# Eight product tiles of each group added by VectorE straight from PSUM, in place of a ScalarE copy and a GpSimd add

## The chip, the cores and the metric

The kernel runs on one core of a Trainium2 chip. The metric is the time of one execution on the device in microseconds, the median of several runs. A core has five engines: TensorE (PE; its weight loads are listed as PEld), VectorE (DVE), ScalarE (ACT), GpSimd (POOL) and SyncE (SP), which here only issues transfers. Each works through its own list of instructions in order, and semaphores hold an instruction until others are done. TensorE writes its results to PSUM, eight banks of 128 x 512 float32.

## What is computed

One layer of a streaming encoder with a convolution half and a retention half, and a feed-forward block, for 1024 prompt frames and 64 frames of a running stream. The change lies in the feed-forward block:

```
f = jnp.square(jax.nn.relu(rmsnorm(h, norm_ffn_w) @ w_up)) @ w_down
return h + f, new_hist, new_state.astype(h.dtype)
```

`w_up` is 1024 x 4096 and `w_down` 4096 x 1024. The outputs are float32.

## The kernel before

The first 450 us or so are projections, retention and the output projection. Then the 4096 columns of the feed-forward block are worked in 16 groups of 256. A group has an **up phase** (the group's columns of `w_up` against all frames, then relu and square) and a **down phase** (the squares against the group's rows of `w_down`, added into `h`, which lies in SBUF).

Both phases use Strassen's scheme in its form with seven products (P1, P2, P6, P5, P7, P4, P3, in this order in the down phase). So besides the blocks A11, A12, A21, A22 of the first factor and B11, B12, B21, B22 of the second there are sums S1 to S4 and T1 to T4. Every float32 factor is **split** into a high and a low part: ScalarE copies the high part (`w_hi_part`, `f_hi`, `d_hi`), VectorE subtracts it from the whole for the low one (`w_lo_part` at L1423 for the weights of the up phase, `f_low` at L1462 for the first factor of the down phase, `d_low` at L1450 for the second). A product is then three matmuls (L1769 to L1771). The up phase of a group is a direct part, the products P1, P2, P6, P5, P7, P3, P4, and a second direct part.

In the down phase each product has four tiles of 128 x 512, `(p, 0)` to `(p, 3)`, each in its own bank. Some products go to two outputs: a product that is not in `FRESH` adds onto the bank of an earlier one, and each tile is added into `h` as its bank stands. For P1, P2, P5, P7 and P4 VectorE adds the bank to `h` (`add`, L1469); `DVE_ADDS` lists these twenty tiles in order. For P6 and P3 ScalarE copies the bank to SBUF (`copy_out`, L911) and GpSimd adds the copy to `h` (`add`, L1700); `COPIES` lists these eight. The two sample tiles are added by VectorE at L1473. TensorE may go on in a bank only when the add or the copy of its last content is done.

All lists are written out by hand. VectorE's list of a down phase (`down_group`) has in this order: the adds of P1, the sample adds, the split of S1, P2's adds, the split of S3, P5's first add, the split of A22, P5's second, P7's adds, the split of S4, P5's last two, and P4's adds with the splits of the next group's A11 and A12 between them. The next up phase (`up_group`) starts with the splits of S2 and S1, then `sample_relu` (L1484 and L1486, which make the first sample part), S3's split and `c_sum` (L1492), the sum that completes C11. ScalarE in the up phase takes the relu of the direct part, the high part of the sample part (f1), that of B11, and then the tap copy (L944), which saves the content of P1's bank before TensorE adds P6 onto it; up product P6 waits for that copy.

GpSimd's list of a group (`group`): T1, T3, T2, T4 (L1707 to L1714) from the loaded blocks of `w_down`, sums S3 and S4 of the first factor in three steps (L1716 to L1723), P6's adds, sums s3, s2, s4, s1 of the next group's `w_up` blocks (L1731 to L1739), P3's adds. SyncE loads the next group's blocks as soon as a product of the down phase has freed their place; B22 comes last, behind P3's last tile.

The tiles of P6 and P3 are copied here, into places of the factors that are free by then:

```
def copy_out(g, p, q):
    act.wait_ge(prod_done, NPROD * g + n_prod(p, q))
    if p == P3 and q < 2:
        act.wait_ge(pool_add, NCOPY * g + n_pool(P6, q))
    act.activation(tmp(p, q), bank_of(p, q)[:, :], ACT.Copy).then_inc(act_copy, 1)
```

## Time and profile before

| | us |
|---|---|
| median of 3 runs | 1273.74 |
| lowest, highest | 1271.61, 1273.97 |
| the profiled execution | 1271.24 |
| its span in the trace | 1269.5 |
| TensorE busy | 1205.7 (95% of the span) |
| VectorE busy | 899.5 (71%) |
| ScalarE busy | 590.9 (47%) |
| GpSimd busy | 463.1 (36%) |

Busy time of TensorE is modelled and matmuls overlap, so 95% doesn't mean that it runs at its peak. The shares are means over the whole span; a group of the feed-forward block takes 47.40 us, and 15 of them follow each other with a down phase like the one described; the sixteenth ends in final tiles of another form. Line numbers (L1469) are those of the kernel before. In the timeline rows the first number is the start in us from the span's start, the second the length, and a bracket at the end gives the idle time of the engine ahead of it and what ended it. A row with "x4" is four instructions in a row.

### The profile page before, as it was taken

How to read it: one execution, taken by the hardware profiler on the slowest of the kernel's cores; microseconds unless marked ns; L12 is line 12 of the kernel's file. 1: busy time of each engine (PE TensorE's matmuls, PEld its weight loads, DVE VectorE, ACT ScalarE, POOL GpSimd, SP SyncE). 2: the span in 40 equal slices, each digit the busy share in tenths (PEclk: the TensorE clock that was granted, in tenths of full speed). 3: DMA queues.
4: the chain of work that ended last, by engine and by line, in shares of the span. 5: the costliest groups of instructions: out<-in, count | busy, mean ns of one | idle time of the engine just before them, and what ended most of it. 6: DMA issues, size and time to landing. Idle time of an engine off the chain costs nothing.

```text
span 1269.5 us, 21094 instructions
## 1 busy us (share of the span) xinstructions
PE 1205.7 (95%) x6491; PEld 1086.4 (86%) x6491; DVE 899.5 (71%) x1656; ACT 590.9 (47%) x1248; POOL 463.1 (36%) x327
## 2 busy tenths in 40 slices
PE   8999999999999999889899899899899899899898
PEld 6899999999998889787787787797797797797786
DVE  5355665666656363778779779779779779779777
ACT  6424334243334333644554554554554554554556
POOL 0000000000000164365476476476476476476442
PEclk9999999999999999899999999999999999999999
DMA  7001111111114422302102102102102102102103
GB/s 261 22 26 47 42 39 35 54 38 37 52 52 157 142 67 88 128 17 67 36 30 66 40 26 66 46 20 66 50 17 66 50 17 66 50 17 66 53 31 141
DMA packets 92287, 75.82 MB, mean 60 GB/s; under 512 B 9672, under 2 KB 75728, under 8 KB 92256
## 3 DMA queue, kind: packets, MB, share of 16 engines
q1 hardware_dynamic: 92112, 75.18, 18.8%
q8 instruction: 16, 0.26, 0.1%
q10 hardware_dynamic: 144, 0.26, 0.1%
q14 instruction: 15, 0.12, 0.0%
HBM read 67.29 MB, written 8.13 MB: 59 GB/s over the span
## 4 chain that ended last, share of the span: by engine, by line
PE 68%; DVE 13%; issue 7%; POOL 5%; ACT 5%; DVEq 1%; DMA 0%; ACTq 0%; SPq 0%; POOLq 0%
PE pp L1769 21%; PE pp L1771 20%; PE pp L1770 20%; DVE fo_lo L1423 3%; DVE h L1469 2%; DVE fo_lo L1462 2%; PE pp L1775 2%; POOL fo_flat L1737 2%; POOL fo_flat L1734 2%; PE pp L1776 2%; ACT do_hi L893 1%; POOL fo_flat L1731 1%; DVE fo_flat L1492 1%; DVE f_raw L1486 1%; ACT fo_flat L936 1%
## 5 line engine op out<-in xcount | busy, mean ns | idle before, releaser
L1769 PE MATMUL pp<-do_hi,fo_hi 128*128 128x512 f32 x452 | 181.4, 401 | 34.3 <-DVE fo_lo L1462 21.0
L1469 DVE TENSOR_TENSOR h<-pp,h 128x512 f32<-128x512 f32 x300 | 194.1, 681 | 14.5 <-PE pp L1771 14.5
L1769 PE MATMUL pp<-hn_hi,ws_hi 128*128 128x368 f32 (+2 forms) x576 | 191.8, 333 | 0.0
L1771 PE MATMUL pp<-hn_hi,ws_lo 128*128 128x368 f32 (+2 forms) x576 | 188.9, 328 | 0.0
L1770 PE MATMUL pp<-hn_lo,ws_hi 128*128 128x368 f32 (+2 forms) x576 | 188.9, 328 | 0.0
L1423 DVE TENSOR_TENSOR fo_lo<-fo_flat,fo_hi 128x512 fp32r<-128x512 f32 x124 | 134.9, 1098 | 61.9 <-ACT fo_hi L871 52.6
L1686 POOL TENSOR_TENSOR fo_hraw<-mid_hi,mid_lo 128x512 f32<-128x512 f32 x9 | 11.4, 1292 | 456.4 <-DVE mid_lo L1411 450.8
L1771 PE MATMUL pp<-do_hi,fo_lo 128*128 128x512 f32 x452 | 176.8, 391 | 0.0
L1770 PE MATMUL pp<-do_lo,fo_hi 128*128 128x512 f32 x452 | 176.7, 391 | 0.0
L1700 POOL TENSOR_TENSOR h<-do_hraw,h 128x512 f32<-128x512 f32 x90 | 142.0, 1605 | 90.3 <-ACT do_hraw L911 90.3
L1769 PE MATMUL pp<-mid_hi,fo_hi 128*128 128x384 f32 (+1 forms) x528 | 171.1, 324 | 0.0
L1771 PE MATMUL pp<-mid_hi,fo_lo 128*128 128x384 f32 (+1 forms) x528 | 170.3, 322 | 0.0
L1770 PE MATMUL pp<-mid_lo,fo_hi 128*128 128x384 f32 (+1 forms) x528 | 170.1, 322 | 0.0
L1769 PEld LDWEIGHTS pp<-do_hi,fo_hi 128*128 128x128 f32 x452 | 85.1, 188 | 67.4 <-issue 25.7
L1462 DVE TENSOR_TENSOR fo_lo<-fo_flat,fo_hi 128x512 fp32r<-128x512 f32 x109 | 121.9, 1119 | 5.9 <-POOL fo_flat L1716 3.0
L911 ACT ACTIVATE do_hraw<-pp 128x512 f32<-128x512 f32 x90 | 54.0, 600 | 124.9 <-PE pp L1771 121.0
L1769 PEld LDWEIGHTS pp<-hn_hi,ws_hi 128*128 128x128 f32 x576 | 108.2, 188 | 0.2
L1770 PEld LDWEIGHTS pp<-hn_lo,ws_hi 128*128 128x128 f32 x576 | 108.3, 188 | 0.0
L1771 PEld LDWEIGHTS pp<-hn_hi,ws_lo 128*128 128x128 f32 x576 | 108.1, 188 | 0.0
L1450 DVE TENSOR_TENSOR do_lo<-do_raw,do_hi 128x512 fp32r<-128x512 f32 x109 | 73.4, 697 | 44.4 <-ACT do_hi L893 40.1
L1769 PEld LDWEIGHTS pp<-mid_hi,fo_hi 128*128 128x128 f32 x528 | 99.1, 188 | 3.8 <-issue 3.1
L1771 PEld LDWEIGHTS pp<-do_hi,fo_lo 128*128 128x128 f32 x452 | 85.0, 188 | 18.3
(248 smaller groups left out, 2485.7 us busy)
## 6 DMA issues: line engine op xcount, KB each, us to landing
fo_flat<-in_w_up SPq DMA_DIRECT2D x64, 256.0 KB, 2.9
do_raw<-in_w_down SPq DMA_DIRECT2D x49, 256.0 KB, 2.6
raw<-in_w_in SPq DMA_DIRECT2D x48, 256.0 KB, 2.9
xr<-in_x_prompt SPq DMA_DIRECT2D x8, 512.0 KB, 6.1
raw<-in_w_out SPq DMA_DIRECT2D x16, 256.0 KB, 3.0
do_hraw<-in_w_down SPq DMA_DIRECT2D x15, 256.0 KB, 2.6
xt_parts<-fo_hraw SPq DMA_DIRECT2D x9, 256.0 KB, 3.2
xt_raw<-xt_parts SPq DMA_DIRECT2D x3, 768.0 KB, 8.4
```

Of the source, the lines that this page charges most:

```text
L911: act.activation(tmp(p, q), bank_of(p, q)[:, :], ACT.Copy).then_inc(act_copy, 1)
L1423: dve.tensor_tensor(fo_lo[:, at, :], fo_raw[:, at, :], fo_hi[:, at, :].bitcast(F32), ALU.subtract).then_inc(ww_ready, 1)
L1450: dve.tensor_tensor(do_lo[:, i, :], do_raw[:, i, :], do_hi[:, i, :].bitcast(F32), ALU.subtract).then_inc(d_ready, 1)
L1462: dve.tensor_tensor(fo_lo[:, i, :], fo_raw[:, i, :], fo_hi[:, i, :].bitcast(F32), ALU.subtract).then_inc(f_ready, 1)
L1469: dve.tensor_tensor(h_part(p, q), bank_of(p, q)[:, :], h_part(p, q), ALU.add).then_inc(dve_add, 1)
L1700: pool.tensor_tensor(h_part(p, q), tmp(p, q), h_part(p, q), ALU.add).then_inc(pool_add, 1)
L1734: pool.tensor_tensor(s2, a22, s3, ALU.subtract).then_inc(ww_sum, 1)
L1737: pool.tensor_tensor(s4, a12, s2, ALU.subtract).then_inc(ww_sum, 1)
L1769: pe.matmul(out, a_hi, b_hi, start=start, stop=False, skip_group_check=again)
L1770: pe.matmul(out, a_hi, b_lo, start=False, stop=False, skip_group_check=again)
L1771: return pe.matmul(out, a_lo, b_hi, start=False, stop=stop, skip_group_check=again)
L1775: pe.matmul(out, a_hi_lo, b_hi, start=start, stop=False)
```

## The change

VectorE adds all 28 tiles. The tiles of P6 stand in `DVE_ADDS` behind those of P2, the tiles of P3 at the end. `COPIES`, `copy_out`, GpSimd's `add`, and the places for the copies go, and with them the waits on their semaphores (`act_copy`, `pool_add`). Where TensorE waited for a copy it now waits for VectorE's add of the same tile. Nothing else in the lists moves. The core of the diff:

```diff
-DVE_ADDS = [(P1, 0), (P1, 1), (P1, 2), (P1, 3), (P2, 0), (P2, 1), (P2, 2), (P2, 3), (P5, 0), (P5, 1), (P7, 0), (P7, 1),
-            (P7, 2), (P7, 3), (P5, 2), (P5, 3), (P4, 0), (P4, 1), (P4, 2), (P4, 3)]
-COPIES = [(P6, 0), (P6, 1), (P6, 2), (P6, 3), (P3, 0), (P3, 1), (P3, 2), (P3, 3)]
+DVE_ADDS = [(P1, 0), (P1, 1), (P1, 2), (P1, 3), (P2, 0), (P2, 1), (P2, 2), (P2, 3),
+            (P6, 0), (P6, 1), (P6, 2), (P6, 3), (P5, 0), (P5, 1), (P7, 0), (P7, 1),
+            (P7, 2), (P7, 3), (P5, 2), (P5, 3), (P4, 0), (P4, 1), (P4, 2), (P4, 3), (P3, 0), (P3, 1), (P3, 2), (P3, 3)]
...
             def d_hi_next(g, name):
-                q = {"B11": 0, "B21": 1, "T2": 2, "T1": 3, "B12": 2}.get(name)
-                if q is not None:
-                    act.wait_ge(pool_add, NCOPY * (g - 1) + n_pool(P3, q))
                 d_hi(g, name)
...
                 f_hi(g, "S4", F_HI)
-                for q in range(QUADS):
-                    copy_out(g, P6, q)
                 if first:
                     xt_hi_part("T1")
-                act.wait_ge(pool_add, NCOPY * g + n_pool(P6, 2))
                 w_hi_part(g + 1, "A11")
-                act.wait_ge(pool_add, NCOPY * g + n_pool(P6, 3))
                 w_hi_part(g + 1, "A12")
-                for q in range(QUADS):
-                    copy_out(g, P3, q)
...
                 w_hi_part(g, "S1")
-                act.wait_ge(pool_add, NCOPY * g + 4)
                 act.wait_ge(samp_add, 2 * g)
                 fold(0)
...
                 add(g, P2, 3)
+                add(g, P6, 0)
+                add(g, P6, 1)
+                add(g, P6, 2)
+                add(g, P6, 3)
                 f_low(g, "S3", F_HI)
...
                 add(g, P4, 3)
+                add(g, P3, 0)
+                add(g, P3, 1)
+                add(g, P3, 2)
+                add(g, P3, 3)
                 if first:
                     xt_lo_part("T1")
...
-                for q in range(QUADS):
-                    add(g, P6, q)
                 a11, a12, a21, a22 = (fo_raw[:, W_AT[name], :] for name in ("A11", "A12", "A21", "A22"))
...
                 pool.tensor_tensor(s1, a21, a22, ALU.add).then_inc(ww_sum, 1)
-                for q in range(QUADS):
-                    add(g, P3, q)
...
                 if a == 0:
                     pe.wait_ge(dve_add, NDVE * (g - 1) + n_dve_add(P4, 0))
                 else:
-                    pe.wait_ge(act_copy, NCOPY * (g - 1) + n_copy(P3, 1))
+                    pe.wait_ge(dve_add, NDVE * (g - 1) + n_dve_add(P3, 1))
...
                     if q == 0 and not first:
-                        pe.wait_ge(act_copy, NCOPY * (g - 1) + n_copy(P3, 0))
+                        pe.wait_ge(dve_add, NDVE * (g - 1) + n_dve_add(P3, 0))
...
                 elif p == P7:
-                    pe.wait_ge(act_copy, NCOPY * g + n_copy(P6, q))
+                    pe.wait_ge(dve_add, NDVE * g + n_dve_add(P6, q))
...
                     else:
-                        pe.wait_ge(act_copy, NCOPY * (g - 1) + n_copy(P3, 2 + nh))
+                        pe.wait_ge(dve_add, NDVE * (g - 1) + n_dve_add(P3, 2 + nh))
...
                 if p == 0:
                     pe.wait_ge(dve_add, NDVE * g)
-                    pe.wait_ge(act_copy, NCOPY * g)
```

What stands in a row on VectorE in the middle of a down phase, inside the loop over groups, is this before: the last add of P2, the split of S3, the first add of P5. `pp2` and `pp3` are pairs of PSUM banks, `h_117` is `h`; REGISTER_ALU rows are the semaphore counts being worked out.

```order
L1469 TENSOR_TENSOR h_117<-pp2,h_117 128x512
L1453 REGISTER_ALU
L1462 TENSOR_TENSOR fo_lo_63<-fo_flat_64,fo_hi_61 128x512
L1465 REGISTER_ALU
L1469 TENSOR_TENSOR h_117<-pp3,h_117 128x512
```

At the same place now (the line numbers are those of the changed kernel, where L1439 is the add and L1432 the split):

```order
L1439 TENSOR_TENSOR h_117<-pp2,h_117 128x512
L1435 REGISTER_ALU
L1439 TENSOR_TENSOR h_117<-pp0,h_117 128x512
L1435 REGISTER_ALU
L1439 TENSOR_TENSOR h_117<-pp0,h_117 128x512
L1435 REGISTER_ALU
L1439 TENSOR_TENSOR h_117<-pp1,h_117 128x512
L1435 REGISTER_ALU
L1439 TENSOR_TENSOR h_117<-pp3,h_117 128x512
L1423 REGISTER_ALU
L1432 TENSOR_TENSOR fo_lo_63<-fo_flat_64,fo_hi_61 128x512
```

The four adds of P6, from `pp0`, `pp0`, `pp1` and `pp3`, stand ahead of the split of S3.

On VectorE at the end of a group, and at the head of the last group, which starts as every up phase does (splits of S2 and S1, then `sample_relu`), before:

```order
L1465 REGISTER_ALU
L1469 TENSOR_TENSOR h_117<-pp0,h_117 128x512
L1465 REGISTER_ALU
L1469 TENSOR_TENSOR h_117<-pp1,h_117 128x512
L1465 REGISTER_ALU
L1469 TENSOR_TENSOR h_117<-pp3,h_117 128x512
L1585 REGISTER_ALU
L1585 COMPARE_AND_BRANCH
L1423 TENSOR_TENSOR fo_lo_63<-fo_flat_64,fo_hi_61 128x512 x2
L1484 TENSOR_SCALAR f1_raw_103<-pp0 128x64
L1486 TENSOR_TENSOR f1_raw_103<-f1_raw_103 128x64
```

and now, from the second of P3's four adds on:

```order
L1439 TENSOR_TENSOR h_117<-pp1,h_117 128x512
L1435 REGISTER_ALU
L1438 REGISTER_ALU
L1439 TENSOR_TENSOR h_117<-pp2,h_117 128x512
L1435 REGISTER_ALU
L1438 REGISTER_ALU
L1439 TENSOR_TENSOR h_117<-pp2,h_117 128x512
L1563 REGISTER_ALU
L1563 COMPARE_AND_BRANCH
L1393 TENSOR_TENSOR fo_lo_63<-fo_flat_64,fo_hi_61 128x512 x2
L1454 TENSOR_SCALAR f1_raw_103<-pp0 128x64
L1456 TENSOR_TENSOR f1_raw_103<-f1_raw_103 128x64
```

P3's adds stand between the last add of P4 (from `pp3` in the first piece) and the two splits of the next group.

On GpSimd at the end of a group, from the sum s4 on, before:

```order
L1737 TENSOR_TENSOR fo_flat_64<-fo_flat_64 128x512
L1738 REGISTER_ALU
L1739 TENSOR_TENSOR fo_flat_64<-fo_flat_64 128x512
L1697 REGISTER_ALU
L1700 TENSOR_TENSOR h_117<-do_hraw_58,h_117 128x512
L1697 REGISTER_ALU
L1700 TENSOR_TENSOR h_117<-do_hraw_58,h_117 128x512
L1697 REGISTER_ALU
L1700 TENSOR_TENSOR h_117<-do_hraw_58,h_117 128x512
L1697 REGISTER_ALU
L1700 TENSOR_TENSOR h_117<-do_hraw_58,h_117 128x512
L1755 REGISTER_ALU
```

and now:

```order
L1707 TENSOR_TENSOR fo_flat_64<-fo_flat_64 128x512
L1708 REGISTER_ALU
L1709 TENSOR_TENSOR fo_flat_64<-fo_flat_64 128x512
L1723 REGISTER_ALU
L1723 COMPARE_AND_BRANCH
```

Behind the sum s1 (L1739, now L1709) the loop turns, and T1 of the next group is GpSimd's next instruction.

## Rows read from the trace of the kernel before

**Rows 1.** The windows view over exactly one group, 812.8 to 860.2.

```profile
core 0: us, PE busy (x) PEld busy (x) DVE busy (x) ACT busy (x) POOL busy (x), PEclk, DMA share, GB/s
812.80:860.20 47.40, 44.15 (x224) 38.57 (x224) 38.93 (x58) 24.39 (x48) 27.63 (x19) 1.00 0.14 44
```

**Rows 2.** Waits of TensorE in that group: us in total, times, longest.

```profile
PE pp L1769 <- DVE fo_lo L1462: 1.5, 1, 1.5
PE pp L1769 <- DVE h L1473: 0.9, 2, 0.7
```

**Rows 3.** Timeline, ScalarE: start, length, instruction. The tap copy of P1.

```profile
891.44 0.47 ACT L944 ACTIVATE fo_hraw<-pp 128x384 f32<-128x384 f32 x1
```

**Rows 4.** Timeline, TensorE: down phase's first matmul, then up products P6 and P5.

```profile
860.47 0.49 PE L1769 MATMUL pp<-do_hi,fo_hi 128*128 128x512 f32 x1 [1.50 <-DVE fo_lo L1462]
...
891.97 0.45 PE L1769 MATMUL pp<-xt_hi,fo_hi 128*128 128x384 f32 x1 [0.71 <-ACT fo_hraw L944]
892.25 0.34 PE L1770 MATMUL pp<-xt_lo,fo_hi 128*128 128x384 f32 x1
...
894.28 0.41 PE L1769 MATMUL pp<-mid_hi,fo_hi 128*128 128x384 f32 x1
```

**Rows 5.** Timeline, VectorE, from the last adds of P4 into the next group.

```profile
861.52 0.22 DVE L1486 TENSOR_TENSOR fo_hraw<-fo_hraw 128x64 f32<-128x64 f32 x1
...
884.73 1.87 DVE L1469 TENSOR_TENSOR h<-pp,h 128x512 f32<-128x512 f32 x3
886.52 1.25 DVE L1423 TENSOR_TENSOR fo_lo<-fo_flat,fo_hi 128x512 fp32r<-128x512 f32 x1
887.70 1.78 DVE L1423 TENSOR_TENSOR fo_lo<-fo_flat,fo_hi 128x512 fp32r<-128x512 f32 x1
...
889.64 1.06 DVE L1486 TENSOR_TENSOR f_raw<-f_raw 128x64 f32<-128x64 f32 x1
892.55 1.11 DVE L1423 TENSOR_TENSOR fo_lo<-fo_flat,fo_hi 128x512 fp32r<-128x512 f32 x1 [1.85 <-ACT fo_hi L871]
```

**Rows 6.** Timeline, GpSimd: last three adds of P3, then T1.

```profile
885.93 1.30 POOL L1700 TENSOR_TENSOR h<-do_hraw,h 128x512 f32<-128x512 f32 x1
887.18 1.74 POOL L1700 TENSOR_TENSOR h<-do_hraw,h 128x512 f32<-128x512 f32 x1
888.88 1.74 POOL L1700 TENSOR_TENSOR h<-do_hraw,h 128x512 f32<-128x512 f32 x1
890.58 1.28 POOL L1707 TENSOR_TENSOR do_raw<-do_hraw,do_raw 128x512 f32<-128x512 f32 x1
```

**Rows 7.** The page's part 5: VectorE's adds from PSUM.

```profile
L1469 DVE TENSOR_TENSOR h<-pp,h 128x512 f32<-128x512 f32 x300 | 194.1, 681 | 14.5 <-PE pp L1771 14.5
```

**Rows 8.** Timeline, VectorE, around the down phase: split of A11, then P2's adds onward.

```profile
858.39 1.76 DVE L1462 TENSOR_TENSOR fo_lo<-fo_flat,fo_hi 128x512 fp32r<-128x512 f32 x1
...
869.44 2.47 DVE L1469 TENSOR_TENSOR h<-pp,h 128x512 f32<-128x512 f32 x4
871.83 1.37 DVE L1462 TENSOR_TENSOR fo_lo<-fo_flat,fo_hi 128x512 fp32r<-128x512 f32 x1
...
874.01 0.89 DVE L1462 TENSOR_TENSOR fo_lo<-fo_flat,fo_hi 128x512 fp32r<-128x512 f32 x1
...
876.22 2.64 DVE L1469 TENSOR_TENSOR h<-pp,h 128x512 f32<-128x512 f32 x4 [0.71 <-PE pp L1771]
878.77 1.28 DVE L1462 TENSOR_TENSOR fo_lo<-fo_flat,fo_hi 128x512 fp32r<-128x512 f32 x1
```

**Rows 9.** Timeline, weight loads of TensorE: the first of down product P7.

```profile
875.02 0.19 PEld L1769 LDWEIGHTS pp<-do_hi,fo_hi 128*128 128x128 f32 x1
```

**Rows 10.** Timeline, SyncE's queue: the issue of B22's load.

```profile
883.74 0.33 SPq L600 DMA_DIRECT2D do_raw<-in_w_down  x1
```

**Rows 11.** The page's part 6: KB each, median us from issue to landing.

```profile
do_raw<-in_w_down SPq DMA_DIRECT2D x49, 256.0 KB, 2.6
```

**Rows 12.** Timeline, ScalarE, the fold in the last group.

```profile
1222.42 0.63 ACT L1035 ACTIVATE do_hraw<-h 64x512 f32<-64x512 f32 x1 [5.41 <-POOL h L1700]
```

**Rows 13.** Timeline, TensorE, P6 in the last group.

```profile
1225.68 0.41 PE L1769 MATMUL pp<-xt_hi,fo_hi 128*128 128x384 f32 x1 [2.66 <-ACT fo_hraw L944]
```

More of the change, by code:

```diff
@@ L121 @@
 ORDER = [*[(P1, q) for q in range(QUADS)], ("sample", 0), ("sample", 1), *[(p, q) for p in range(P2, OPS) for q in range(QUADS)]]
-DVE_ADDS = [(P1, 0), (P1, 1), (P1, 2), (P1, 3), (P2, 0), (P2, 1), (P2, 2), (P2, 3), (P5, 0), (P5, 1), (P7, 0), (P7, 1),
-            (P7, 2), (P7, 3), (P5, 2), (P5, 3), (P4, 0), (P4, 1), (P4, 2), (P4, 3)]
-COPIES = [(P6, 0), (P6, 1), (P6, 2), (P6, 3), (P3, 0), (P3, 1), (P3, 2), (P3, 3)]
+DVE_ADDS = [(P1, 0), (P1, 1), (P1, 2), (P1, 3), (P2, 0), (P2, 1), (P2, 2), (P2, 3),
+            (P6, 0), (P6, 1), (P6, 2), (P6, 3), (P5, 0), (P5, 1), (P7, 0), (P7, 1),
+            (P7, 2), (P7, 3), (P5, 2), (P5, 3), (P4, 0), (P4, 1), (P4, 2), (P4, 3), (P3, 0), (P3, 1), (P3, 2), (P3, 3)]
 NPROD = 30
-NDVE, NCOPY = len(DVE_ADDS), len(COPIES)
+NDVE = len(DVE_ADDS)
 SUMS = ["T1", "T3", "T2", "T4"]
@@ L361, in build @@
         dve_add = sem("dve_add")
-        act_copy = sem("act_copy")
-        pool_add = sem("pool_add")
         samp_add = sem("samp_add")
@@ L443, in n_dve_add @@
             return DVE_ADDS.index((p, q)) + 1
-        def n_copy(p, q):
-            return COPIES.index((p, q)) + 1
-        def n_pool(p, q):
-            return COPIES.index((p, q)) + 5
         def n_up(name):
@@ L489, in tap @@
             return fo_raw[:, A_AT["S2"], 0:SB] if name == "P6" else fo_hraw[:, A_AT["S4"], 0:SB]
-        def tmp(p, q):
-            if p == P3:
-                return do_hraw[:, [P1, P2, P6, P5][q], :]
-            return [do_hraw[:, P1, :], do_hraw[:, P2, :], fo_hraw[:, W_AT["A11"], :], fo_hraw[:, W_AT["A12"], :]][q]
         def y_buf(p, n, sl):
@@ L905, in f_hi @@
                     act.activation(fo_hi[:, A_AT[name], :], fo_raw[:, A_AT[name], :], ACT.Copy).then_inc(f_hi_ready, 1)
-            def copy_out(g, p, q):
-                act.wait_ge(prod_done, NPROD * g + n_prod(p, q))
-                if p == P3 and q < 2:
-                    act.wait_ge(pool_add, NCOPY * g + n_pool(P6, q))
-                act.activation(tmp(p, q), bank_of(p, q)[:, :], ACT.Copy).then_inc(act_copy, 1)
             def rectified(a, col, w, bank, count):
@@ L1159, in _ @@
             dve.sem_inc(f_ready, 1)
-            dve.sem_inc(pool_add, 4)
             dve.sem_inc(s_new_out, 1)
@@ L1694, in pair_parts @@
                 pool.tensor_tensor(parts[3], parts[3], parts[1], ALU.subtract).then_inc(part_sum, 1)
-            def add(g, p, q):
-                pool.wait_ge(act_copy, NCOPY * g + n_copy(p, q))
-                if p == P3:
-                    pool.wait_ge(pool_add, NCOPY * g + n_pool(P6, q))
-                pool.tensor_tensor(h_part(p, q), tmp(p, q), h_part(p, q), ALU.add).then_inc(pool_add, 1)
             def group(g):
```

## The prediction

> **What bounds the kernel now.** I read the waits first, then one period of the group loop engine by engine. The kernel repeats one group of sixteen with a period of 47.40 us; the row for exactly one period has TensorE at 44.15 us busy and VectorE at 38.93 us [rows 1]. In that period TensorE waits four times, 3.1 us in all: 1.5 us for a split of VectorE (L1462) ahead of the first product of the down phase, 0.9 us in two pieces for the sample adds (L1473), and 0.7 us for ScalarE's tap copy (L944) ahead of P6, the third up product [rows 2 to 4]. Everything else of TensorE runs back to back. So VectorE has 8.5 us to spare by its total, but a total says little: what counts is whether what it does ahead of each of these four places, and ahead of the places where TensorE now doesn't wait, comes later.
>
> The fourth place is the one that the change touches. The tap copy starts at 891.44 and TensorE at 891.97 [rows 3, 4]. ScalarE runs f1's split and B11's split just ahead of it, and both stand behind the small product of VectorE, L1486, which ends at 889.64 + 1.06 = 890.70 [rows 5]. From the end of that instruction to TensorE's start are 1.27 us. I call the end of L1486 **T**. T is late because of GpSimd: L1486 works on 64 columns and takes 0.22 us later in the group, here 1.06, and the two splits ahead of it take 1.25 and 1.78 [rows 5], where one takes 0.68 without GpSimd (the first split listed in rows 8 shows what the company costs, too: 1.76).
>
> The rows say how that goes. GpSimd's four adds of P3 (L1700) end at 887.23, 888.92 and 890.62, and VectorE's split of S2, asked for at 886.52, S1's, asked for at 887.70, and L1486 end at 887.77, 889.48 and 890.70, each 0.1 to 0.55 us behind one of these three [rows 5, 6]. In return two of the GpSimd adds take 1.74 where one takes 1.30. So an instruction of VectorE whose two operands are both in SBUF and one of GpSimd take turns, whole instructions at a time. VectorE's adds that read a product from PSUM don't: three of them at 884.73 take 1.87 us beside GpSimd's adds, and 300 of them have a mean of 681 ns [rows 5, 7].
>
> The Trainium skill says the same (SBUF — State Buffer, Who interferes with whom): a VectorE instruction with two SBUF inputs contends with a GpSimd one that reads SBUF, and one with at most one SBUF input doesn't. By that rule, as by the rows, the eight new adds are not slowed by GpSimd.
>
> **The change part by part.** *Removed:* eight copies of ScalarE and eight adds of GpSimd in each of 15 groups. GpSimd loses four adds behind S4 of the first factor and four at the end of the group. No wait of TensorE ends on them directly, so their removal is worth only what they do to VectorE.
>
> *The four adds of P6.* They go in ahead of the split of S3, at 871.83. Four adds in a row take 2.47 us, one each 0.60 us, so S3's split starts at 874.23. It took 1.37 us because GpSimd was adding; GpSimd is now idle there, so I take 0.68, as an add takes alone, and it ends at 874.91 [rows 7, 8]. TensorE loads weights for P7's first tile, which needs it, at 875.02 [rows 9]. From the end of a split to TensorE's start took 0.32 us at the start of the down phase (858.39 + 1.76 = 860.15, start 860.47) [rows 4, 8], with more waits in a row there. This costs 0 to 0.2 us; I take **0.1 us** in each of 15 groups, 1.5 us. From there VectorE gets back what it lost: it idled 0.71 us ahead of 876.22 and the split of A22 took 0.89 instead of 0.68 [rows 8]. Walked on in steps of 0.60: P5's add 874.83, A22 875.43, P5's second 876.03, P7's adds from 876.63 instead of 876.22. S4's split then starts at 879.03 instead of 878.77, but it took 1.28 [rows 8] because it waited for its turn behind GpSimd's s3, whose start TensorE sets with P7 and which doesn't move; so it ends at 880.05 as before. The first add of P7 ends at 877.31, and P4's first load, twelve matmuls of 0.23 behind P7's (0.173 for 384 columns in rows 4, scaled to 512: an estimate), comes at 877.8. Here the change is free.
>
> The new wait of P7's tiles on these adds instead of the copies is not the last one: the last of the four adds ends at 874.31, and P7's first load is at 875.02.
>
> *The four adds of P3.* They stand between the last add of P4, whose slot ends at 886.52, and the splits of S2 and S1 of the next group. The order of the next group's instructions is unchanged, so S2's split, S1's split and L1486 come 4 x 0.60 = 2.40 us later: 888.92 instead of 886.52. Without any turn-taking they would take 0.60 + 0.60 + 0.46 (L1484 and L1486 some 0.23 each), and T would be 890.58, 0.1 us ahead of today's 890.70. The added 2.40 us and what turn-taking costs today almost cancel.
>
> *But GpSimd's next work moves in.* Behind its four adds GpSimd forms T1, T3, T2 and T4 of the next group's second factor, at 890.58 today [rows 6]. It now comes to T1 at 884.22, where the first add stood; B11 and B12 are long there. T3 needs B22, whose load is issued at 883.74 and lands 2.6 us later, at 886.34 [rows 10, 11]. Each sum takes 1.28 with a step of 1.25 [rows 6]: T3 886.4 to 887.7, T2 to 888.93, T4 from 889.0. VectorE asks for S2's split at 888.92. It gets its turn at 888.93 and ends at 889.6; T4 then ends at 890.75; S1's split, asked for at 889.52, ends 0.55 behind it at 891.3; the two instructions of L1484 and L1486 make T = **891.71**. If T4 gets its turn first, T is 891.84; if B22 lands 0.2 us earlier or 0.3 later, T is 891.6 or 891.9. So T comes **1.0 us** later (0.9 to 1.2), and as the 1.27 us from T to TensorE don't change, so does P6.
>
> *What is given back.* P5 starts 2.31 us after P6 (891.97 to 894.28); the first step of P6 is 0.28 and the eleven others 0.173, 2.19 in all, so 0.12 us of it is a wait for C11's sum, behind S3's split that took 1.11 beside GpSimd [rows 4, 5]. GpSimd is now through by then, and this 0.12 goes. Further on, up to the 1.50 us stall at the next down phase, each step hangs on an up product of TensorE and moves with it; GpSimd's S3 and S4 sums do too. So nothing more is absorbed: 1.01 - 0.12 = 0.89 us in each transition into groups 1 to 14, **14 x 0.89 = 12.5 us**.
>
> *The last transition.* Into group 15 there are no T sums, and ScalarE there waited 5.41 us for GpSimd's last add before its fold; TensorE stood 2.66 us instead of 0.71 [rows 12, 13]. Now the fold waits for the sample adds alone, T is as in the case without turn-taking, and TensorE starts 1.27 us behind it: the last group is shifted by 331.76 us against the one above (1225.68 - 891.97, less the 1.95 of longer wait), T is 890.58 + 331.76 = 1222.34, P6 starts at 1223.6 instead of 1225.68. **-2.0 us.**
>
> *Sum:* 12.5 + 1.5 - 2.0 = +12.0 us. The profiled execution took 1271.24 (span 1269.5), 2.5 below the median of the runs, 1273.74. The sum gives 1283.2 on the one and 1285.7 on the other; I take 1284.5.
>
> One price can be read in two ways. By the rows an add from PSUM takes 681 ns, 0.60 from start to start, as one with both operands in SBUF. The Trainium skill's table (VectorE: DVE Perf Modes, The TRN2 errata) has 62 cycles of 0.96 GHz more for a PSUM source, 65 ns; by it the four P3 adds would push T by another 0.26 us, and the sum would be 3.6 us higher. The rows of this kernel have been measured in the same queue, so the sum goes by them.
>
> **The rivals.** *A, faster: the turns fall apart.* If T3, T2 and T4 are through before 888.9, or if VectorE's two splits and L1486 go through in one piece, T is 890.58. Then each transition gains 0.12 + 0.12, 14 x -0.24 = -3.4, with the last -2.0 and the P7 term between 0 and 1.5: -5.4 to -3.9, some 1269. For it: GpSimd has eight adds of 1.30 to 1.74 less to do in a group [rows 6]. Against it: B22's load can't be issued before P3's last tile (883.74), and 2.6 us of landing and three sums of 1.25 make 890.1. The Trainium skill leans this way (GPSIMD Engine Reference, Engine selection: elementwise adds belong on VectorE, GpSimd is about half as fast). Chance 0.14.
>
> *B, no change: one turn only.* S2 and S1 together wait for one half of a sum, T is 0.3 to 0.4 later than today: 14 x 0.25 + 0 - 2.0 = +1.5, 1274 to 1276. It needs T4 to be put off behind both splits. Against it: at 886.52 to 889.47 two splits in a row let a GpSimd add in between them [rows 5, 6]. Chance 0.13.
>
> *C, slower still: three turns as now.* If the sums of GpSimd stretch until L1486, each of the three pays as it does today: T = 890.70 + 2.4. 14 x 2.3 - 2.0 + 1.5 = +32, 1305. It needs GpSimd to be busy at 891.5, with B22 landing a microsecond later than its median. Milder forms (the P6 adds make P7 late by 0.3, adds spaced by 0.66) give +17 to +20, 1291 to 1293. Chance 0.11 for all of them, most of it for the mild ones.
>
> **How the numbers follow.** The forecast has 0.62, with 1280 to 1288 as its own range. Slower by over 0.2% (2.5 us, about what a measurement of this kernel tells from no change): forecast and C, 0.73. Within: B, 0.13. Faster: A, 0.14. The range leaves out A and the far end of C: 1272 to 1293.
>
> **What would show it.** In the profile after: ahead of P6 TensorE waits some 1.7 us instead of 0.7 for the tap copy, the period is 48.3 to 48.5 us, the splits of S2 and S1 at the head of a group take 2.3 us or more together with a GpSimd sum ending between them, and L1486 behind them takes 0.22. S3's split ahead of P7 takes 0.68. The stall of 1.5 us at the down phase and the 0.9 us at the sample adds stay. The wait ahead of P6 in the last group falls from 2.66 to about 0.6. I am wrong if the splits of S2 and S1 take 1.28 together (A), or if TensorE shows a new wait ahead of P7, P4 or P3 of over 0.2 us.

## The result, and the profile after

The changed kernel took 1283.11 us (median of 4 runs, 1281.87 to 1284.50) beside 1272.75 for the kernel before: a ratio of 1.0082, 95% interval 1.0064 to 1.0099. Run again later in this study, the same program took 1277.43 us (1275.49 to 1278.46) beside 1270.75: 1.0047 [1.0028, 1.0065]. It is slower both times, by 0.8 per cent once and by half a per cent once. The first profiled execution took 1282.72 (span 1281.0), the second 1278.46 (span 1276.7). What makes the difference between the two is told below, since it decides how much of the forecast was right.

One period of the group loop by the windows view (columns as in [rows 1]); first execution, then second:

```profile
813.50:861.72 48.22, 43.96 (x226) 38.59 (x226) 40.29 (x65) 19.84 (x41) 15.60 (x11) 1.00 0.14 44
```
```profile
812.00:860.05 48.05, 43.90 (x226) 38.62 (x225) 40.13 (x66) 19.82 (x41) 15.70 (x11) 1.00 0.14 44
```

The period was 47.40. GpSimd lost 12 us of work in it and ScalarE 4.6, and VectorE gained only 1.2 to 1.4, although it has eight more instructions of 680 ns. They come 0.60 us apart, 4.8 us in all, and some 3.5 us went that waiting for GpSimd had added to the length of its other instructions (S3's split takes 0.68 for 1.37, L1456 0.22 for 1.06). So each of the three engines is well below the period, and yet the period is 0.66 to 0.83 longer.

The page's part 5 shows what one add costs now (against [rows 7], 681 ns):

```profile
L1439 DVE TENSOR_TENSOR h<-pp,h 128x512 f32<-128x512 f32 x420 | 262.4, 680 | 0.0
```

The waits of TensorE over the whole span (us in total, times, longest). Before, the line of the tap copy reads

```profile
PE pp L1769 <- ACT fo_hraw L944: 14.6, 15, 2.7
```

and the other two 21.0 us for the split and 12.5 for the sample adds. In the changed kernel, first execution:

```profile
PE pp L1737 <- ACT fo_hraw L925: 28.0, 15, 3.3
PE pp L1737 <- DVE fo_lo L1432: 21.1, 14, 1.5
PE pp L1737 <- DVE h L1443: 12.5, 28, 0.7
```

One line has changed: the wait for ScalarE's tap copy (L925, L944 before) has grown from 14.6 to 28.0 us. The timeline of TensorE shows it at its place, ahead of P6 in two groups that follow each other; the two waits between them (1.49 and 0.67) are still those of [rows 4] and [rows 2]:

```profile
850.87 0.44 PE L1737 MATMUL pp<-xt_hi,fo_hi 128*128 128x384 f32 x1 [1.84 <-ACT fo_hraw L925]
...
866.54 0.49 PE L1737 MATMUL pp<-do_hi,fo_hi 128*128 128x512 f32 x1 [1.49 <-DVE fo_lo L1432]
...
873.74 0.51 PE L1737 MATMUL pp<-do_hi,fo_hi 128*128 128x512 f32 x1 [0.67 <-DVE h L1443]
...
899.20 0.44 PE L1737 MATMUL pp<-xt_hi,fo_hi 128*128 128x384 f32 x1 [1.97 <-ACT fo_hraw L925]
...
1237.19 0.41 PE L1737 MATMUL pp<-xt_hi,fo_hi 128*128 128x384 f32 x1 [0.68 <-ACT fo_hraw L925]
```

The last of them is the last group: 0.68 where [rows 13] has 2.66.

VectorE at the head of the second of these groups (L1439 adds from PSUM, L1393 splits of the up phase, L1456 is the L1486 of before); it answers to [rows 5]:

```profile
890.73 4.26 DVE L1439 TENSOR_TENSOR h<-pp,h 128x512 f32<-128x512 f32 x7
894.91 2.66 DVE L1393 TENSOR_TENSOR fo_lo<-fo_flat,fo_hi 128x512 fp32r<-128x512 f32 x2
...
897.74 0.22 DVE L1456 TENSOR_TENSOR f_raw<-f_raw 128x64 f32<-128x64 f32 x1
899.79 0.69 DVE L1393 TENSOR_TENSOR fo_lo<-fo_flat,fo_hi 128x512 fp32r<-128x512 f32 x1 [1.83 <-ACT fo_hi L858]
```

GpSimd beside it (T1, T3, T2, T4), answering to [rows 6], and SyncE's issue of B22's load [rows 10]:

```profile
890.20 1.76 POOL L1679 TENSOR_TENSOR do_raw<-do_hraw,do_raw 128x512 f32<-128x512 f32 x1
892.78 1.30 POOL L1681 TENSOR_TENSOR do_raw<-do_hraw,do_raw 128x512 f32<-128x512 f32 x1 [0.82 <-DMA do_raw<-in_w_down]
894.04 1.29 POOL L1683 TENSOR_TENSOR do_raw<-do_raw 128x512 f32<-128x512 f32 x1
895.41 1.61 POOL L1686 TENSOR_TENSOR do_raw<-do_raw 128x512 f32<-128x512 f32 x1
```
```profile
889.73 0.33 SPq L587 DMA_DIRECT2D do_raw<-in_w_down  x1
```

The seven adds (three of P4, four of P3) take 4.26 us beside T1 and T3 and aren't slowed. Then VectorE's two splits ask for their turn at 894.91. T2 is running until 895.33, so the first split has to wait for it; T4 goes next (895.41 to 897.02) and the second split waits for that one: 2.66 us for two that need 1.28. The small product L1456 is behind GpSimd's last sum and takes 0.22 instead of 1.06. It ends at 897.96, 1.24 us ahead of TensorE's start (1.27 before).

### Where the time is, transition by transition

The starts of P6 cut the span into pieces. Apart from the last 1 to 3 us of the span, the second execution of the changed kernel has TensorE at half of its clock for the same 10.2 us in all as that of the kernel before, so these two compare directly:

| piece | before | changed, second execution | difference |
|---|---|---|---|
| up to P6 of group 1 | 558.68 | 559.62 | +0.94 |
| group 1 to group 2 | 48.93 | 49.63 | +0.70 |
| twelve periods after that | 568.73 | 576.65 | +7.92, 0.66 each |
| to P6 of the last group | 49.34 | 47.03 | -2.31 |
| from there to the end | 43.80 | 43.80 | 0 |
| span | 1269.5 | 1276.7 | +7.2 |

In the first execution the four differences are -0.09, -0.83, +14.69 and -2.26, +11.5 for the span. Its twelve periods hold two things more. B22's load landed later: T3 starts 3.05 us after the issue above, 2.58 in the second execution (issue at 888.41). Over the groups the median is 2.92 us in the first execution and 2.61 in the second, and the page's median from issue to landing, 2.6 before [rows 11], is 2.9 in the first:

```profile
do_raw<-in_w_down SPq DMA_DIRECT2D x49, 256.0 KB, 2.9
```

Within the first execution the wait ahead of P6 goes with this from group to group: T3 2.73 us behind the issue and a wait of 1.68, then 2.83 and 1.75, 2.92 and 1.84, 3.05 and 1.97. So the wait hangs on the T sums, as the prediction says. In the second, with 2.54 to 2.67 us, it is 1.67 or 1.68 in all the groups from 2 to 14.

In the second execution GpSimd's sums stand earlier against VectorE's splits. Its rows, of GpSimd, VectorE and TensorE:

```profile
890.99 1.30 POOL L1681 TENSOR_TENSOR do_raw<-do_hraw,do_raw 128x512 f32<-128x512 f32 x1 [0.36 <-DMA do_raw<-in_w_down]
...
893.63 1.79 POOL L1686 TENSOR_TENSOR do_raw<-do_raw 128x512 f32<-128x512 f32 x1
```
```profile
893.59 2.38 DVE L1393 TENSOR_TENSOR fo_lo<-fo_flat,fo_hi 128x512 fp32r<-128x512 f32 x2
```
```profile
897.60 0.45 PE L1737 MATMUL pp<-xt_hi,fo_hi 128*128 128x384 f32 x1 [1.68 <-ACT fo_hraw L925]
```

The pair of splits takes 2.38 instead of 2.66, and TensorE's wait is 1.68 instead of a median of 1.85. That is 12 x (0.83 - 0.66) = 2.0 us. The other thing is the clock, 4.7 us in these periods (three stretches of 1.58); it has its own part at the end.

### The profile page after: what moved, and what is told of

The parts are those of the page before. It is cut to its first block, busy times and chain, and to the rows that moved or that the text cites. A ratio compares the mean times of both kernels' runs of the same rounds, so it can differ in the third digit from the quotient of the medians.

```text
span 1281.0 us, 20763 instructions
## 1 busy us (share of the span) xinstructions
PE 1206.2 (94%) x6491; PEld 1089.8 (85%) x6491; DVE 920.1 (72%) x1776; ACT 523.6 (41%) x1128; POOL 280.3 (22%) x207
## 4 chain that ended last, share of the span: by engine, by line
PE 72%; DVE 15%; issue 6%; ACT 5%; DVEq 1%; DMA 0%; ACTq 0%; POOL 0%; SPq 0%; POOLq 0%
PE pp L1737 22%; PE pp L1739 21%; PE pp L1738 21%; DVE h L1439 6%; DVE fo_lo L1393 3%; DVE fo_lo L1432 2%; PE pp L1743 2%; ACT do_hi L880 1%; PE pp L1744 1%; DVE fo_flat L1462 1%; ACT fo_flat L917 1%; DVE h L1443 1%; DVE do_lo L1420 1%; ACT fo_flat L919 1%; PE pp L1934 1%
## 5 line engine op out<-in xcount | busy, mean ns | idle before, releaser
L1439 DVE TENSOR_TENSOR h<-pp,h 128x512 f32<-128x512 f32 x420 | 262.4, 680 | 0.0
L1739 PE MATMUL pp<-hn_hi,ws_lo 128*128 128x368 f32 (+2 forms) x576 | 188.9, 328 | 0.0
L1739 PE MATMUL pp<-do_hi,fo_lo 128*128 128x512 f32 x452 | 176.6, 391 | 0.0
L858 ACT ACTIVATE fo_hi<-fo_flat 128x512 fp32r<-128x512 f32 x124 | 77.6, 627 | 240.5 <-POOL fo_flat L1704 115.7
L1739 PE MATMUL pp<-mid_hi,fo_lo 128*128 128x384 f32 (+1 forms) x528 | 170.9, 324 | 0.0
L1393 DVE TENSOR_TENSOR fo_lo<-fo_flat,fo_hi 128x512 fp32r<-128x512 f32 x124 | 117.9, 962 | 61.7 <-ACT fo_hi L858 52.4
L1664 POOL TENSOR_TENSOR fo_hraw<-mid_hi,mid_lo 128x512 f32<-128x512 f32 x9 | 11.4, 1293 | 456.4 <-DVE mid_lo L1381 450.8
L1432 DVE TENSOR_TENSOR fo_lo<-fo_flat,fo_hi 128x512 fp32r<-128x512 f32 x109 | 106.3, 976 | 5.8 <-POOL fo_flat L1688 2.9
L1739 PEld LDWEIGHTS pp<-hn_hi,ws_lo 128*128 128x128 f32 x576 | 108.1, 188 | 0.0
L1420 DVE TENSOR_TENSOR do_lo<-do_raw,do_hi 128x512 fp32r<-128x512 f32 x109 | 73.3, 696 | 44.6 <-ACT do_hi L880 40.3
L1738 PEld LDWEIGHTS pp<-mid_lo,fo_hi 128*128 128x128 f32 x528 | 100.1, 190 | 0.6
L1739 PEld LDWEIGHTS pp<-do_hi,fo_lo 128*128 128x128 f32 x452 | 84.9, 188 | 18.3
```

What stands on the lines that cost most here:

```text
L858: act.activation(fo_hi[:, at, :], fo_raw[:, at, :], ACT.Copy).then_inc(ww_hi, 1)
L1393: dve.tensor_tensor(fo_lo[:, at, :], fo_raw[:, at, :], fo_hi[:, at, :].bitcast(F32), ALU.subtract).then_inc(ww_ready, 1)
L1420: dve.tensor_tensor(do_lo[:, i, :], do_raw[:, i, :], do_hi[:, i, :].bitcast(F32), ALU.subtract).then_inc(d_ready, 1)
L1432: dve.tensor_tensor(fo_lo[:, i, :], fo_raw[:, i, :], fo_hi[:, i, :].bitcast(F32), ALU.subtract).then_inc(f_ready, 1)
L1439: dve.tensor_tensor(h_part(p, q), bank_of(p, q)[:, :], h_part(p, q), ALU.add).then_inc(dve_add, 1)
L1738: pe.matmul(out, a_hi, b_lo, start=False, stop=False, skip_group_check=again)
```

## The experiments

Each ratio is against the kernel before, run beside it (median 1271.19 for the first four experiments, 1270.75 for the last four). The wait ahead of P6 and the period are those of an ordinary group without half-clock stretches. Lines of an experiment's rows are its own; L numbers shift by a few.

| kernel | us, median | ratio [95%] | wait ahead of P6 | period |
|---|---|---|---|---|
| before | 1272.75, then 1271.19 and 1270.75 | | 0.71 | 47.39 |
| changed, first / second | 1283.11 / 1277.43 | 1.0082 / 1.0047 | 1.85 / 1.68 | 48.22 / 48.05 |
| only P6 moved | 1270.32 | 0.9983 [0.9971, 0.9996] | 0.71 | 47.28 |
| only P3 moved | 1277.73 | 1.0040 [1.0027, 1.0052] | 1.67 | 48.01 |
| sums held | 1265.54 | 0.9944 [0.9922, 0.9966] | 0.58 | 47.36 |
| adds later | 1267.45 | 0.9964 [0.9947, 0.9980] | 1.03 to 1.17 | 47.47 |
| both | 1246.60 | 0.9808 [0.9790, 0.9825] | none | 46.08 |
| both, S4 held | 1250.14 | 0.9837 [0.9819, 0.9854] | none | 46.40 |
| before, P3 held | 1303.37 | 1.0254 [1.0236, 1.0273] | none; 2.04 ahead of P7 | about 49.5 |

### One half of the change at a time

First only P6's four tiles are added by VectorE and P3's stay with ScalarE and GpSimd:

```diff
 DVE_ADDS: ... (P2, 2), (P2, 3),
+          (P6, 0), (P6, 1), (P6, 2), (P6, 3),
           (P5, 0), (P5, 1), (P7, 0), ...
-COPIES = [(P6, 0), (P6, 1), (P6, 2), (P6, 3), (P3, 0), (P3, 1), (P3, 2), (P3, 3)]
+COPIES = [(P3, 0), (P3, 1), (P3, 2), (P3, 3)]
```

> The kernel before with only the four tiles of P6 added by VectorE; P3 is still copied by ScalarE and added by GpSimd. Theory (the 2.4 us of P3's adds ahead of the next group's splits of S2 and S1 cost, P6's adds do not): the time of before, 1270 to 1275 us, a wait of 0.7 us ahead of P6 of the up phase, L1486 still 1.06 us. Rival (VectorE is loaded by any added work, half of the adds cost half): 1278 us.

Then the reverse:

```diff
 DVE_ADDS: ... (P4, 0), (P4, 1), (P4, 2), (P4, 3)
+          , (P3, 0), (P3, 1), (P3, 2), (P3, 3)
-COPIES = [(P6, 0), (P6, 1), (P6, 2), (P6, 3), (P3, 0), (P3, 1), (P3, 2), (P3, 3)]
+COPIES = [(P6, 0), (P6, 1), (P6, 2), (P6, 3)]
```

> The kernel before with only the four tiles of P3 added by VectorE; P6 is still copied and added by GpSimd. Theory: the whole cost of the change, 1281 to 1285 us, with 1.8 to 1.9 us of wait ahead of P6 and the splits of S2 and S1 at 2.6 us together. Rival (load): 1278 us.

In both, an add of P3 waits for the other engine's add of the same tile of P6, as the two go to the same part of `h`. The waits of TensorE for the tap copy, first with P6 alone, then with P3 alone:

```profile
PE pp L1762 <- ACT fo_hraw L942: 15.5, 15, 3.5
```
```profile
PE pp L1762 <- ACT fo_hraw L942: 24.9, 15, 2.5
```

P6's adds cost nothing: 0.71 us ahead of P6 as before, no wait ahead of P7, and the period is 0.11 shorter. The prediction's term of 0.1 us per group at P7 isn't there. P3's adds alone make the loss of the second execution: the wait is 1.67, the period 48.01 for 48.05, and the two splits take 2.38 us. I had expected 1281 to 1285 us, and 1277.73 is the number of the rival (1278, half of the adds cost half). What tells the two apart is not this number but the run with P6 alone, in which the other half costs nothing. The loss beside the kernel before is 6.5 us, for 6.7 with both halves in the second set of runs. The wait and the splits that I expected (1.8 to 1.9, 2.6) are those of the first execution of the changed kernel; the page's median landing is 2.6 us here, as in the second.

```profile
886.81 4.26 DVE L1464 TENSOR_TENSOR h<-pp,h 128x512 f32<-128x512 f32 x7
891.00 2.38 DVE L1416 TENSOR_TENSOR fo_lo<-fo_flat,fo_hi 128x512 fp32r<-128x512 f32 x2
```

### Is it the turns, or VectorE's added 2.4 us?

The prediction says that the four adds of P3 would be nearly free if GpSimd's sums were not there. So in the changed kernel GpSimd is made to wait ahead of T3 for the small product (L1456) of the group. The first group is taken out of the loop and doesn't wait.

```diff
-            def group(g):
+            def group(g, held):
...
+                if held:
+                    pool.wait_ge(s_relu, 2 * g + 1)
                 # T3, T2, T4
```

> The changed kernel with one wait more: GpSimd starts T3 of a group (and so T2 and T4 behind it) only when the first sample part of the group is made (s_relu), except in group 0. Theory (P3's adds alone cost nothing beyond what turn-taking cost before; it is the T sums that moved in beside the splits of S2 and S1 that make T late): the splits of S2 and S1 take 1.28 us together, the wait ahead of P6 is 0.6 us, 1268 to 1271 us. Rival (the 2.4 us of added work make T late, whoever works beside): no gain, 1283 us.

VectorE and TensorE of that kernel:

```profile
881.29 4.26 DVE L1439 TENSOR_TENSOR h<-pp,h 128x512 f32<-128x512 f32 x7
885.48 1.28 DVE L1393 TENSOR_TENSOR fo_lo<-fo_flat,fo_hi 128x512 fp32r<-128x512 f32 x2
...
886.92 0.23 DVE L1456 TENSOR_TENSOR f_raw<-f_raw 128x64 f32<-128x64 f32 x1
```
```profile
PE pp L1740 <- ACT fo_hraw L925: 9.4, 15, 1.2
```

The seven adds take 4.26 as in the changed kernel, and the two splits take 1.28 instead of 2.38 to 2.66. The wait for the tap copy, 9.4 us over the span, is below what it was before the change (14.6). With one wait of GpSimd the loss is gone, the period is 47.36 against 47.39, and the kernel beats the one before by 0.56%. So without the turns there is no loss: the added 2.40 us and what turn-taking cost before cancel, to 0.13 us in TensorE's wait (0.58 against 0.71), as forecast (0.12). The time is below the 1268 to 1271 that I had expected, but little of the 5.7 us by which the span fell against before comes from the ordinary groups: the twelve periods give 0.4, the piece up to P6 of group 1 gives 1.8, the next 1.57 (one half-clock stretch that this execution doesn't have), and the last transition 1.9.

The other way to part adds and splits is to let the splits go first. P3's adds of the group before go behind the small product and behind C11's sum:

```diff
 def up_group(g):
...
     sample_relu(g, 0)
+    add(g - 1, P3, 0)
+    add(g - 1, P3, 1)
...
     c_sum(g, "C11")
+    add(g - 1, P3, 2)
+    add(g - 1, P3, 3)
...
 def down_group(g):
...
-    add(g, P3, 0)
-    add(g, P3, 1)
-    add(g, P3, 2)
-    add(g, P3, 3)
```

> The changed kernel with P3's adds moved behind the next group's first sample part: two of them before S3's split, two behind the sum of C11, in front of S4's split. The T sums of GpSimd are not held. Theory (turns): the splits of S2 and S1 and L1456 now fall beside T3, T2 and T4 and pay three turns, T is 0.2 to 0.5 us later than in the kernel before, 1273 to 1278 us. Rival (work on VectorE ahead of T is all that counts): T comes 2.4 us earlier, the wait ahead of P6 is gone, 1260 us.

```profile
885.97 3.31 DVE L1393 TENSOR_TENSOR fo_lo<-fo_flat,fo_hi 128x512 fp32r<-128x512 f32 x2
889.45 1.07 DVE L1456 TENSOR_TENSOR f_raw<-f_raw 128x64 f32<-128x64 f32 x1
890.43 1.28 DVE L1439 TENSOR_TENSOR h<-pp,h 128x512 f32<-128x512 f32 x2
```
```profile
886.99 1.74 POOL L1687 TENSOR_TENSOR do_raw<-do_raw 128x512 f32<-128x512 f32 x1
888.81 1.62 POOL L1690 TENSOR_TENSOR do_raw<-do_raw 128x512 f32<-128x512 f32 x1
```

Here the splits come 2.4 us earlier than in the changed kernel, and meet T3, T2 and T4 all three: 3.31 us for the two splits and 1.07 for a product of 64 columns that takes 0.23 alone. That is the pattern of [rows 5, 6] with other work on GpSimd's side, as my theory had it. The size was off: I had 1273 to 1278, and it took 1267.45. TensorE's wait ahead of P6 is 0.3 to 0.5 us longer than before the change, but the period only 0.08, so the rest comes back elsewhere in the group (0.2 of it between P6 and P5). The gain over the kernel before is at the two ends: 0.8 us up to P6 of group 1, and 3.1 in the last transition, where the wait of 2.66 [rows 13] is gone altogether (the tap copy is waited for 14 times, not 15). The rival was wrong too: the wait ahead of P6 stayed. Against the changed kernel it shows that the loss needs both, the adds ahead of the splits and the turns: with the adds behind them, three turns cost 0.08 us in a period where the change cost 0.66.

```profile
PE pp L1741 <- ACT fo_hraw L925: 17.3, 14, 3.0
```

### Both

> The changed kernel with both edits of the two runs before: T3, T2 and T4 held until the first sample part is made, and P3's adds behind that part and behind the sum of C11. Theory (turns and added work together make T late): the splits of S2 and S1 take 1.28 us together from the moment the last add of P4 is through, T comes 2.4 us earlier than in the kernel with the hold alone, the 0.6 us of wait ahead of P6 go, the period falls from 47.37 to 46.7 or 46.8 us, 1256 to 1259 us. Rival (the wait ahead of P6 hangs on something else in ScalarE's list by then): 1264 to 1266 us as with the hold alone.

One period of that kernel, from P6 to P6 or, as here, from one down phase to the next, and the waits of TensorE:

```profile
848.80:894.88 46.08, 43.63 (x224) 38.63 (x225) 39.52 (x66) 20.03 (x40) 15.69 (x11) 1.00 0.14 46
```
```profile
PE pp L1744 <- DVE fo_lo L1432: 21.2, 15, 1.5
PE pp L1744 <- DVE h L1443: 12.7, 28, 0.7
```

The wait for the tap copy is gone altogether. 1246.60 us is 1.9% below the kernel before, more than the two parts give apart (0.56% and 0.36%). Each alone leaves another cause for the same lateness: with the sums held, the adds still stand ahead of the splits; with the adds moved, the splits still meet the sums. It is also 10 us better than I had expected (1256 to 1259, with a period of 46.7 or 46.8), as I had counted only the wait of 0.6 ahead of P6. A period is 1.31 shorter: 0.99 between the down phase's start and P6 (31.50 to 30.51), which is the wait of 0.71 and 0.28 more around P6, and 0.33 between P6 and the next down phase (15.90 to 15.57), where P5's wait of 0.12 was. Of the 24.0 us by which the span fell, the twelve middle periods are 15.9, the last transition 3.3, the step from group 1 to group 2 2.8 (1.6 of it a half-clock stretch that isn't there), and the piece ahead of it 1.9. This is the best version found.

```profile
876.20 0.23 DVE L1456 TENSOR_TENSOR f_raw<-f_raw 128x64 f32<-128x64 f32 x1
876.40 1.29 DVE L1439 TENSOR_TENSOR h<-pp,h 128x512 f32<-128x512 f32 x2
```
```profile
876.50 1.30 POOL L1687 TENSOR_TENSOR do_raw<-do_hraw,do_raw 128x512 f32<-128x512 f32 x1 [2.31 <-DVE f_raw L1456]
```

GpSimd stands for 2.31 us ahead of T3, and nobody waits for it. What VectorE does beside T3 now is adds from PSUM, which don't take turns.

### The same idea at the next wait

The largest wait left is 1.5 us ahead of the down phase, behind a split that takes 1.76 beside GpSimd's S4 sum [rows 8]. So in the version with both, GpSimd is also held ahead of S4's first step until VectorE's split of A11 for the down phase is done.

```diff
+                pool.wait_ge(f_ready, NF_PARTS * g + 2)
                 # S4, first step
```

> The kernel with hold and moved adds, and GpSimd's first step of S4 held until A11's split of the down phase is done. A11's split then takes 0.68 us instead of 1.76. Theory A (the 1.5 us wait ahead of the down phase is this turn too): the wait falls to 0.5 us, 15 x 1.0 us, some 1243 us. Rival (VectorE's list from there to the sample adds is full, and the gain comes back as a longer wait ahead of P2's third tile): the two waits together stay at 2.4 us, no more than 3 us faster than the kernel without this hold.

```profile
848.24 0.49 PE L1745 MATMUL pp<-do_hi,fo_hi 128*128 128x512 f32 x1 [0.40 <-DVE fo_lo L1432]
852.69 0.47 PE L1751 MATMUL pp<-do_hi,f_parts 128*128 128x512 f32 x1 [1.42 <-DVE fo_hi L1426]
```

The wait falls from 1.50 to 0.40 as wanted, and 4.4 us later there is a new one of 1.42 for a split of 64 columns (L1426). VectorE (L1420 splits the down factor) and GpSimd's S4 step show why:

```profile
848.13 1.78 DVE L1420 TENSOR_TENSOR do_lo<-do_raw,do_hi 128x512 fp32r<-128x512 f32 x1 [0.22 <-ACT do_hi L880]
```
```profile
848.09 1.29 POOL L1698 TENSOR_TENSOR fo_hraw<-fo_flat 128x512 f32<-128x512 f32 x1 [1.92 <-DVE fo_lo L1432]
```

Released by one split, the step starts just ahead of the next, which now takes the 1.78, and the small splits for f12 stand behind that. The turn was moved, not removed. The period is 0.32 longer and the kernel 0.3% slower than with both edits alone, where theory A had 15 us less (its 1243 goes by the 1258 that I expected for both edits). The rival was right that the wait only moves, but not on the place: it had it ahead of P2's third tile, and it came ahead of the f12 product, while the waits for the sample adds stayed (12.7 us in all in both kernels).

### The turns of the kernel before

If the turns cost the kernel before too, holding its P3 adds behind the small product should take away its 0.71 us ahead of P6:

```diff
-            def group(g):
+            def group(g, held):
...
+                if held:
+                    pool.wait_ge(s_relu, 2 * g + 3)
                 for q in range(QUADS):
                     add(g, P3, q)
```

> The kernel before with one wait more: GpSimd adds the tiles of P3 only when the first sample part of the next group is made, except ahead of the last group. Theory (the wait of 0.7 us ahead of P6 in the kernel before is turn-taking alone): the splits of S2 and S1 take 1.28 us together, T comes 2.5 us earlier, no wait ahead of P6 in groups 1 to 14, 14 x 0.7, 1260 to 1263 us. Rival (it only moves: P3's adds, then 1.3 us apart, delay B11's high part, which ScalarE makes ahead of the tap copy): 1268 to 1272 us with the wait still there.

```profile
854.79 2.99 POOL L1700 TENSOR_TENSOR h<-do_hraw,h 128x512 f32<-128x512 f32 x2
857.75 1.29 POOL L1707 TENSOR_TENSOR do_raw<-do_hraw,do_raw 128x512 f32<-128x512 f32 x1
```
```profile
859.07 0.63 ACT L893 ACTIVATE do_hi<-do_raw 128x512 fp32r<-128x512 f32 x1 [3.84 <-POOL do_raw L1707]
```
```profile
861.61 0.44 PE L1772 MATMUL pp<-xt_hi,fo_hi 128*128 128x384 f32 x1 [2.04 <-ACT fo_flat L944]
```

The splits went free (1.28 us for two) and the wait ahead of P6 went with them, but 1303.37 us is 2.5% slower, and neither number I had given was met. T1 now stands behind four delayed adds; ScalarE's rounding of T1 waits 3.84 us for it, and with it, in ScalarE's queue, the tap copy that P7 of the up phase needs. That wait is 28.5 us in 14 groups, more than was won, and many groups have a half-clock stretch on top. So in the kernel before the turns could not be taken away for a gain by holding P3. It is the change that makes holding possible: with P3 off GpSimd there is nothing but T3, T2 and T4 to be held, and these are not urgent.

### The changed kernel again

Unchanged, beside the same runs of before as the last three:

> The changed kernel itself once more, for the size of T's delay, for B22's landing and for the stretches of lower granted clock. Theory (T hangs on the end of T4, and so on B22's landing): with a landing of 2.6 us the wait ahead of P6 is 1.67 us and the period 48.0, with 2.9 to 3.0 us it is 1.85 and 48.2. If the three stretches of half clock in the groups come with the longer wait, they are there again; if they were chance, they are elsewhere or gone, and the time is 3 to 5 us lower.

It took 1277.43 us. Its rows and its table stand in the first section. The page's median landing is 2.6 us, the wait ahead of P6 1.68 and the period 48.05, as expected for that landing; the middle groups have no half-clock stretch. As the waits were shorter too, this doesn't tell whether the three stretches of the first execution came with the longer waits or by chance.

## Why the prediction was right or wrong

I predicted 1284.5 us, on the terms +12.0, and slower with 0.73. It came out at 1283.1, slower, by +11.5 in the profiled execution. The verdict and the mechanism held; the close number is in part luck, as the comparison without the disturbances (+7.2) shows. The second median, 1277.43, lies below my own range of 1280 to 1288, and neither period (48.22, 48.05) reaches the 48.3 to 48.5 that I had named as a sign.

*Right, with its size.* T comes later by the turns with T2 and T4: T against the down phase's start is 31.10 us in the second execution (865.27 to 896.36) and was 30.23 (860.47 to 890.70), and with what had been given back ahead of it (0.11) that makes 0.98 for the 1.0 forecast. The two splits take 2.38 to 2.66 ("2.3 or more"), the small product 0.22, the path from T to TensorE is unchanged, the wait ahead of P6 is 1.68 to 1.85 ("some 1.7"), the waits of 1.5 and 0.9 stayed. The experiments with one half, with the sums held and with the adds later show the cause: P3's adds, and the turns with the T sums that they bring the splits into. The last transition: -2.3 for -2.0, its wait 0.68 for 0.6.

*Wrong: the 0.1 us at P7* (1.5 us in the sum). I carried over 0.32 us from the end of a split to TensorE's start, from a place with several waits in a row. Here the split of S3 and the weight load behind it read (VectorE, then the weight loads, changed kernel)

```profile
880.18 0.68 DVE L1432 TENSOR_TENSOR fo_lo<-fo_flat,fo_hi 128x512 fp32r<-128x512 f32 x1
```
```profile
880.99 0.19 PEld L1737 LDWEIGHTS pp<-do_hi,fo_hi 128*128 128x128 f32 x1
```

so 0.13 us from its end at 880.86 to the load, which comes 14.45 us after the down phase's start where it was 14.55 [rows 4, 9]. Nothing waited. The lower end of the range that I gave for it (0) was the value.

*Wrong: "nothing more is absorbed"*, the 0.12 that I let be given back in each transition. Between P6 and the down phase 0.19 comes back (15.90 to 15.71 in the second execution), and 0.11 more in the down phase, where a stop of 0.15 us ahead of the f12 product (863.63 in the trace before) is gone. So a transition costs 0.66 to 0.70, not 0.89 (0.94 up to P6 of group 1), and 14 of them some 3 us less than forecast. I had followed the critical steps only, and had let the small stops beside them stand.

*What filled the gap.* 12.0 - 1.5 - 3.0 = 7.5 is what the second execution shows, +7.2. In the first, B22's landing at a median of 2.92 instead of 2.61 us made each of twelve periods 0.17 longer, +2.0; the prediction had priced that ("0.3 later": T 0.2 later). And TensorE ran at half clock in three more groups in the middle, +4.7, and for less time at the start, where the first two pieces of the table are 1.0 and 1.5 shorter: +2.2 net, which the prediction had not foreseen at all. 7.2 + 2.0 + 2.2 makes 11.4, for the 11.5 measured.

*The rivals.* Their totals are a little off their own terms: from the base of 1272.5 that the forecast uses, A's -5.4 to -3.9 gives 1267 to 1269, and the mild forms of C, +17 to +20, give 1289.5 to 1292.5. A (turns fall apart) did not come by itself; the kernel with the sums held is A made by hand. It took 1265.5 where A had some 1269, by another sum: 0.03 us won in a period for the 0.24 that I gave it, and a half-clock stretch less. B (one turn) and C (three turns) did not come: two turns were shown, and L1456 took 0.22. The kernel with the adds later shows what three turns look like. On the price of a PSUM source the rows decide: the adds took 680 ns, 0.60 from start to start, as a split with both operands in SBUF does beside no GpSimd sum, and T moved by no more than the turns explain. By the 62 cycles that the Trainium skill has for it (VectorE: DVE Perf Modes, The TRN2 errata), 65 ns, T would by an estimate have been 0.26 us later still; the trace doesn't agree with that.

## What to carry to other kernels

Work taken off an engine is not gone from its neighbours' way: ask what that engine does next, when its inputs allow it to start, and what it then collides with. Where two engines take turns, a wait of the one that nobody waits for is a tool; it gave back more here than the change had cost, but only where what stands behind the held work isn't urgent (it cost 2.5% where T1 stood behind it). And a predicted total that fits doesn't show that its terms do: compare piece by piece, between executions that have the same disturbances.

## What the runs showed of the hardware

In three of the middle groups of the first execution, and nowhere in the middle of the second, the clock granted to TensorE fell after the wait ahead of P6. The windows view around one of them (the clock column is a mean over the window):

```profile
606.00:610.00 4.00, 3.31 (x14) 3.31 (x15) 1.16 (x2) 3.18 (x8) 0.00 (x0) 0.75 0.00 0
610.00:612.00 2.00, 2.00 (x9) 2.00 (x8) 1.90 (x4) 1.49 (x4) 0.00 (x0) 0.64 0.00 0
```

TensorE had stood for 1.75 us, started P6 at 606.69, and within it the step from matmul to matmul goes from 0.17 us to 0.32: 1.2 instead of 2.4 GHz.

```profile
608.36 0.52 PE L1739 MATMUL pp<-xt_hi,fo_lo 128*128 128x384 f32 x1
608.68 0.52 PE L1737 MATMUL pp<-xt_hi,fo_hi 128*128 128x384 f32 x1
```

It lasts 3.4 us, and the way from P6 to the down phase takes 17.26 instead of 15.68: 1.58 us each, after waits of 1.75, 1.83 and 1.86. Other waits of the same length in the same execution, up to 1.97, were not followed by it, and none of 1.67 or 1.68 was in the middle groups of two other executions. In the kernel before with P3 held, such a stretch came at 8 of the 14 waits of 2.04 us. The kernel with the sums held has no half-clock stretch before the last 2 us of its span. What decides between two equal waits stays open; no experiment was made on it. For a reader of such numbers: a wait of 1.8 us may cost twice its length.

The turns between VectorE and GpSimd hold for the smallest instruction too: a product of 64 columns, 0.23 us alone, took 1.06 [rows 5] and 1.07 where a GpSimd sum came ahead of it. And the same load of 256 KB, by the same program, started its reader at a median of 2.61 us after its issue in one execution and 2.92 in another, which is worth 0.17 us per group here.
